# Convolution half of four row blocks' projection moved into the first half of attention

## The edit

For the last four row blocks, the 8 matmuls over `mixC` of each column group are issued in 64 pieces of two during the first 8 heads; the input rows are added to each result, and the sum is stored to a DRAM tensor `xmid`. The tail reads `xmid` in place of the input and does the 8 matmuls over `mixA` alone. The gate is multiplied into the output weights (`fold`, 16 operations on VectorE), so that evacuation no longer multiplies by it. In the tail the squares go to ScalarE, and the end of a block is spread between the column groups of the next. PV of a head's first two pairs is issued in its third step, the four exponential buffers replace three, and the two reciprocals of a head become one. Two of the four loads of output weights start during the convolution.

```diff
+        if i in (5, 6):
+            load(f"wo{i - 5}", wo[i - 5], dr["w_out"][i - 5])
...
-    for c in range(4):
+    for c in range(2, 4):
         load(f"wo{c}", wo[c], dr["w_out"][c])
...
     def emit_norm(it):
-        for j in range(2):
-            P.op(V_, lambda e, j=j: e.reciprocal(...))
...
+        P.op(V_, lambda e: e.reciprocal(r2, sums), [r2], [sums])
+        for q in range(4):
+            P.stt(o[:, q, :], o_bank(q // 2)[:, q % 2, 0:128], r[:, q:q + 1], bias_v[:, g, :], ALU.mult, ALU.add)
...
+    def fold(c, k0):
+        w = wo[c][:, k0:k0 + 4, :]
+        P.tt(V_, w, w, gate_bc[:, c * 512:c * 512 + 512].unsqueeze(1).broadcast_to([128, 4, 512]), ALU.mult)
...
     def x_load(blk):
+        if blk < 4:
+            src = dr["xown"][blk * 128:blk * 128 + 128, :]
+        else:
+            P.final_wait("sync", [f"xm{i}" for i in range(4)])
+            src = dr["xmid"][blk * 128 - 512:blk * 128 - 384, :]
...
     def y_evac(blk, c, b, eng=V_):
-        P.tt(V_, ytmp[:], bank(b), gate_bc[:, cs], ALU.mult)
-        P.tt(V_, x[:, cs], x[:, cs], ytmp[:], ALU.add)
-        P.stt(ytmp[:], x[:, cs], 1.0, x[:, cs], ALU.mult, ALU.mult, accum=ss4[blk % 2][:, c:c + 1])
+        P.tt(V_, x, x, bank(b), ALU.add)
+        if eng == V_:
+            P.stt(ytmp[:], x, 1.0, x, ALU.mult, ALU.mult, accum=acc)
+        else:
+            P.act(ytmp[:], x, AF.Square, accum=acc)
...
+    def early(n, j):
+        c, blk = n // 4, 4 + n % 4
+        for kc in (8 + 2 * j, 9 + 2 * j):
+            y_mm(blk, c, kc, 7, kc == 8, kc == 15)
+        if j == 3:
+            x = xc[n % 4][:]
+            P.tt(V_, x, x, bank(7), ALU.add)
+            P.dma("sync", f"xm{n % 4}", dr["xmid"][blk * 128 - 512:blk * 128 - 384, c * 512:c * 512 + 512], x)
+            if n + 4 < 16:
+                xc_load(n + 4)
...
+    fill0 = [(n, j) for n in range(16) for j in range(4)]
+    first = 9
+    for c, i0 in enumerate((4, 8, 22, 39)):
+        for k in range(4):
+            folds[i0 + k] = (c, 4 * k)
...
         emit_exp(i)
-        if i > 0:
+        if p == 0 and it > 0:
             emit_pv(i - 1)
-            if p == 0:
-                emit_norm(it - 1)
-        if p == 3 and it > 0:
+            emit_norm(it - 1)
+        elif p == 2:
+            emit_pv(i - 2)
+            emit_pv(i - 1)
+        elif p > 2:
+            emit_pv(i - 1)
+        if p == 4 and it > 0:
             emit_turn(it - 1)
+        if i in folds:
+            fold(*folds[i])
...
+        if it < 8:
+            while fill0 and done0 < (i - first) * 64 // (132 - first):
+                early(*fill0.pop(0))
+                done0 += 1
...
+    for c in range(4):
+        for kc in range(7):
+            y_mm(4, c, kc, c, kc == 0, False)
...
     for blk in range(5, 8):
         for c in range(4):
             b = (4 + c) if blk % 2 else c
-            for kc in kcs:
-                y_mm(blk, c, kc, b)
-            y_evac(blk, c, b)
-        for f in y_end(blk):
-            f()
+            for kc in range(8):
+                y_mm(blk, c, kc, b, kc == 0, kc == 7)
+            y_evac(blk, c, b, "scalar")
+            if c == 0:
+                end[0]()
+                end[1]()
+            elif c == 1:
+                end[2]()
+            elif c == 2:
+                end[3]()
+        end = y_end(blk)
```

More of the change, by code:

```diff
@@ L242, in build_program @@
     out = nc.dram_tensor("out", [OWN, D], F32, kind="ExternalOutput").ap()
+    dr["xmid"] = nc.dram_tensor("xmid", [512, D], F32, kind="Internal").ap()
     with ExitStack() as es:
@@ L333, in body @@
     wo = [at(f"wo{i}", [128, 16, 512], BF16, SL[s]) for i, s in enumerate((2, 3, 0, 5))]
-    xo = [at(f"xo{i}", [128, D], F32, o) for i, o in enumerate((SL[6], SL[1], SL[6] + 8192, SL[1] + 8192))]
+    xo = [at(f"xo{i}", [128, D], F32, o) for i, o in enumerate((SL[6], SL[1], SL[8], work0 + 12288, SL[6] + 8192))]
     sqk = [wk(f"sqk{i}", [128, 2, 4, 128], F32, o) for i, o in enumerate((0, 10240))]
@@ L350, in body @@
     sgc = wk("sgc", [128, 1024], F32, 16448)
-    PT = [wk(f"PT{i}", [128, 1024], BF16, 2048 * i) for i in range(3)]
-    on = [wk(f"on{i}", [128, 4, 128], BF16, 6144 + 1024 * i) for i in range(2)]
-    ytmp = wk("ytmp", [128, 512], F32, 8192)
+    PT = [wk(f"PT{i}", [128, 1024], BF16, 2048 * i) for i in range(4)]
+    on = [wk(f"on{i}", [128, 4, 128], BF16, 8192 + 1024 * i) for i in range(2)]
+    ytmp = wk("ytmp", [128, 512], F32, 10240)
+    xc = [wk(f"xc{i}", [128, 512], F32, 12288 + 2048 * i) for i in range(4)]
     def bank(b, n=512):
@@ L771, in body @@
     P.tt(V_, gs, bank(7, 256), gs, ALU.add)
-    P.dma("sync", "fg", fg_sb[:], dr["fg"])
     sm_scale = 1.0 / math.sqrt(128.0)
@@ L786, in emit_exp @@
     def emit_exp(i):
-        P.act(PT[i % 3][:], bank2((i % 2) * 2), AF.Exp, scale=sm_scale, bias=smx[:, 2:3])
+        P.act(PT[i % 4][:], bank2((i % 2) * 2), AF.Exp, scale=sm_scale, bias=smx[:, 2:3])
     def o_bank(j):
@@ L800, in emit_pv @@
             for q in range(4):
-                P.mm(o_bank(q // 2)[:, q % 2, :], PT[i % 3][:, c * 512 + q * 128:c * 512 + q * 128 + 128],
+                P.mm(o_bank(q // 2)[:, q % 2, :], PT[i % 4][:, c * 512 + q * 128:c * 512 + q * 128 + 128],
                      V[:, ch, g, :], False, ch == NCHUNK - 1 and q % 2 == 1,
@@ L807, in emit_norm @@
         r, o = rc[it % 2], on[it % 2]
-        for j in range(2):
[L809 to L813, removed]
+        sums = ps[:, 2048:3072].rearrange("p (j x) -> p j x", j=2)[:, :, 128:259:130]
+        r2 = r[:].rearrange("p (j b) -> p j b", j=2)
+        P.op(V_, lambda e: e.reciprocal(r2, sums), [r2], [sums])
+        for q in range(4):
+            P.stt(o[:, q, :], o_bank(q // 2)[:, q % 2, 0:128], r[:, q:q + 1], bias_v[:, g, :], ALU.mult, ALU.add)
     def emit_turn(it):
@@ L820, in emit_turn, with y_mm, y_evac @@
         P.tt(V_, mixA[:, h, tt * 512:tt * 512 + 512], pt[:, 0:512], sga[tt][:, h, :], ALU.mult)
-    def xbuf(blk):
-        return blk % 2 if blk < 4 else blk - 4
+    def fold(c, k0):
+        w = wo[c][:, k0:k0 + 4, :]
+        P.tt(V_, w, w, gate_bc[:, c * 512:c * 512 + 512].unsqueeze(1).broadcast_to([128, 4, 512]), ALU.mult)
+    xbuf = (0, 1, 0, 1, 2, 3, 0, 4)
     def x_load(blk):
-        P.dma("sync", f"xo{xbuf(blk)}", xo[xbuf(blk)][:], dr["xown"][blk * 128:blk * 128 + 128, :])
-    def y_mm(blk, c, kc, b):
-        src = mixA if kc < 8 else mixC
[L830 to L834, removed]
-        P.tt(V_, ytmp[:], bank(b), gate_bc[:, cs], ALU.mult)
-        P.tt(V_, x[:, cs], x[:, cs], ytmp[:], ALU.add)
-        P.stt(ytmp[:], x[:, cs], 1.0, x[:, cs], ALU.mult, ALU.mult, accum=ss4[blk % 2][:, c:c + 1])
+        if blk < 4:
[3 more added lines that the diff above has]
+            src = dr["xmid"][blk * 128 - 512:blk * 128 - 384, :]
+        P.dma("sync", f"xo{xbuf[blk]}", xo[xbuf[blk]][:], src)
+    def y_mm(blk, c, kc, b, start, stop):
+        src = mixA if kc < 8 else mixC
+        P.mm(bank(b), src[:, kc % 8, blk * 128:blk * 128 + 128], wo[c][:, kc, :], start, stop, stop)
+    def y_evac(blk, c, b, eng=V_):
+        x = xo[xbuf[blk]][:, c * 512:c * 512 + 512]
+        P.tt(V_, x, x, bank(b), ALU.add)
+        acc = ss4[blk % 2][:, c:c + 1]
+        if eng == V_:
+            P.stt(ytmp[:], x, 1.0, x, ALU.mult, ALU.mult, accum=acc)
+        else:
+            P.act(ytmp[:], x, AF.Square, accum=acc)
     def y_end(blk):
-        x = xo[xbuf(blk)]
+        x = xo[xbuf[blk]]
         r = rso[blk % 2]
@@ L853, in c, with xc_load @@
             P.stt(x[:, cs], x[:, cs], r[:, 0:1], fg_sb[:, cs], ALU.mult, ALU.mult)
-            P.dma("sync", f"out{xbuf(blk)}{hf}", out[blk * 128:blk * 128 + 128, cs], x[:, cs])
-            if hf == 1 and blk < 4:
+            P.dma("sync", f"out{xbuf[blk]}{hf}", out[blk * 128:blk * 128 + 128, cs], x[:, cs])
+            if hf == 1 and blk in (0, 1):
                 x_load(blk + 2)
+            if hf == 1 and blk == 2:
+                x_load(6)
         return [a, b, lambda: c(0), lambda: c(1)]
-    kcs = list(range(8, 16)) + list(range(8))
-    fill = [(blk, c, j) for blk in range(4) for c in range(4) for j in range(8)]
+    def xc_load(n):
+        c, blk = n // 4, 4 + n % 4
+        P.dma("sync", f"xc{n % 4}", xc[n % 4][:], dr["xown"][blk * 128:blk * 128 + 128, c * 512:c * 512 + 512])
+    def early(n, j):
+        c, blk = n // 4, 4 + n % 4
+        for kc in (8 + 2 * j, 9 + 2 * j):
[6 more added lines that the diff above has]
+                xc_load(n + 4)
+    kcs = list(range(8, 16)) + list(range(8))
+    fill0 = [(n, j) for n in range(16) for j in range(4)]
+    fill1 = [(blk, c, j) for blk in range(4) for c in range(4) for j in range(8)]
+    first = 9
+    folds = {}
+    for c, i0 in enumerate((4, 8, 22, 39)):
+        for k in range(4):
+            folds[i0 + k] = (c, 4 * k)
     later = {}
+    done0 = 0
+    for n in range(4):
+        xc_load(n)
     emit_s(0)
@@ L868, in body @@
         emit_exp(i)
-        if i > 0:
+        if p == 0 and it > 0:
```

(47 more changed lines are left out.)

## What the kernel has to compute

```python
attn = silu(ga) * latent_attention(q, k, v, kc, vc)     # 1,024 wide
conv = conv_branch(b, cg, hh, gc, conv_w[layer])        # 1,024 wide
y = jnp.concatenate([attn, conv], axis=-1) @ w_out[layer]
x = x + gate[:, None, :] * y
return rms_norm(x, final_norm_g)
```

## Baseline

| what | value |
|---|---|
| time, median of 3 | 1103.71 us (1103.5 to 1104.65) |
| profiled execution: time, span of its slowest core | 1102.39 us, 1100.9 us |
| spans of the 8 cores | 1089.1 to 1100.9 us |
| 760 to 840 us (first half of attention): PE, ScalarE busy, exponentials | 73.84 us, 72.37 us, 72 |
| 840 to 900 us (second half): PE, ScalarE busy, exponentials | 57.71 us, 47.11 us, 45 |
| 1060 to 1080 us (tail): PE, VectorE busy | 20.00 us, 17.03 us |

### One profiled run, no edit

One profiled execution on the slowest core, in us unless ns is written; L12 is line 12 of the kernel. 1 busy time (PEld: TensorE's weight loads), 2 busy tenths in 40 slices (PEclk: granted clock), 3 DMA queues, 4 the chain that ended last, 5 costly groups with the idle time before them and its releaser, 6 DMA issues.

```text
span 1100.9 us, 17627 instructions; the slowest of 8 cores (1089.1 to 1100.9 us)
## 1 busy us (share of the span) xinstructions
PE 929.0 (84%) x6932; PEld 520.8 (47%) x6932; DVE 343.5 (31%) x623; ACT 456.5 (41%) x706; POOL 57.7 (5%) x59
## 2 busy tenths in 40 slices
PE   0009994884799879999999999999999998999995
PEld 0006552542444434444444444656666655565542
DVE  1001211263568465422111222010011233333287
ACT  0001110244556635100000002998988777777300
POOL 1000003200000000011111111000000000000000
PEclk9999996988799989999999999999999999999998
DMA  8999999429443535666655321960002020201311
GB/s 134 169 170 171 168 171 214 115 77 209 135 78 78 114 81 153 113 115 116 115 104 96 70 39 48 168 130 1 2 1 78 1 78 1 78 21 58 154 72 81
DMA packets 12001, 109.40 MB, mean 99 GB/s; under 512 B 1296, under 2 KB 1296, under 8 KB 5008
## 3 DMA queue, kind: packets, MB, share of 16 engines
q0 software_dynamic: 5616, 73.40, 38.2%
q1 hardware_dynamic: 6304, 34.87, 8.7%
HBM read 173.28 MB, written 8.39 MB: 165 GB/s over the span
## 4 chain that ended last, share of the span: by engine, by line
PE 68%; DMA 15%; DVE 8%; issue 4%; ACT 4%; DVEq 0%; POOL 0%; ACTq 0%; POOLq 0%; SPq 0%
PE PS L173 67%; DMA wst<-w_mod 7%; DMA xb<-xT 4%; DMA x<-xq 2%; DVE on L208 1%; DMA tabk<-tab 1%; DVE xo L195 1%; ACT PT L192 1%; DVE ytmp L195 1%; ACT hT L192 1%; PE PS L176 1%; DVE kraw L195 1%; ACT kraw L192 1%; DVE x L195 1%; DVE xo L208 1%
## 5 line engine op out<-in xcount | busy, mean ns | idle before, releaser
L192 ACT ACTIVATE PT<-PS,smx 128x1024 bf16<-128x1024 f32 x272 | 288.5, 1114 | 56.6 <-PE PS L173 56.4
L173 PE MATMUL PS<-hT,wcv 128*128 128x512 bf16 x1024 | 228.9, 378 | 0.0
L173 PEld LDWEIGHTS PS<-V,PT 128*128 128x128 bf16 x2176 | 146.8, 98 | 62.1 <-issue 2.2
L173 PE MATMUL PS<-V,PT 128*128 128x130 bf16 x2176 | 169.3, 221 | 0.4 <-ACT PT L192 0.4
L173 PE MATMUL PS<-qT,KT 128*128 128x512 bf16 x544 | 162.7, 381 | 2.7 <-ACT PT L192 2.5
L173 PEld LDWEIGHTS PS<-hT,wcv 128*128 128x128 bf16 x1024 | 98.4, 97 | 117.5
L173 PE MATMUL PS<-wkv,xb 128*128 128x512 bf16 x384 | 85.2, 383 | 0.0
L173 PE MATMUL PS<-s_bf,wst 128*128 128x2 bf16 x512 | 14.5, 164 | 83.1 <-DMA wst<-w_mod 83.1
L173 PE MATMUL PS<-wo,mixC 128*128 128x512 bf16 x256 | 68.7, 381 | 1.4 <-DVE ytmp L195 0.2
L173 PE MATMUL PS<-wo,mixA 128*128 128x512 bf16 x256 | 68.3, 379 | 0.0
L173 PEld LDWEIGHTS PS<-qT,KT 128*128 128x128 bf16 x544 | 44.4, 97 | 46.2 <-issue 4.3
(11 more groups left out here) (124 smaller groups left out, 856.7 us busy)
## 6 DMA issues: line engine op xcount, KB each, us to landing
wst<-w_mod POOLq DMA_DIRECT2D x8, 2048.0 KB, 34.1
wcv<-w_conv POOLq DMA_DIRECT2D x8, 2048.0 KB, 15.9
xb<-xT POOLq DMA_DIRECT2D x6, 2048.0 KB, 49.5
x<-xq SPq DMA_DIRECT2D x4, 2048.0 KB, 23.9
wgt<-w_gate POOLq DMA_DIRECT2D x8, 1024.0 KB, 17.7
wo<-w_out POOLq DMA_DIRECT2D x4, 2048.0 KB, 36.2
xo<-xown SPq DMA_DIRECT2D x8, 1024.0 KB, 5.2
out<-xo SPq DMA_DIRECT2D x16, 512.0 KB, 2.7
```

Source lines behind the costliest of these rows:

```text
L173: self.op("tensor", lambda e: e.matmul(out, lhsT, rhs, start=start, stop=stop), [out], [lhsT, rhs], signal)
L192: self.op("scalar", lambda e: e.activation(out=out, in_=in_, func=func, **kw), outs, ins)
```

## A guess before measuring

The prediction took ScalarE to pace the first half of attention and TensorE to be full in the second half and tail. Its terms, +4 +3 -7 -28 -5 = -33 us, gave 1071 us, range 1063 to 1081 us.

## Measured

The edit saved 2.6% of the run time.

The changed kernel takes 1076.52 us against 1104.18 us for the kernel before, run beside it: a ratio of 0.9742 with a 95% interval of 0.972 to 0.9764, 27.7 us less. The profiled executions have spans of 1075.2 us (core 4, after) and 1100.9 us (core 6, before).

What follows compares the result with a forecast made beforehand.

Steps and rivals of the forecast that it cites:

- the direction: Whole kernel: faster by over 0.2% with chance 0.95, within 0.2% 0.02, slower 0.03.
- -28 for the matmuls: Tail: 128 matmuls leave it as 64 pieces of two at 0.44 us, none hidden there, -28 us.
- -5 for VectorE's lag: Tail: last row sum's lag of about 7 us behind the last matmuls falls to about 2 us, -5 us.
- Delayed PV and the second half: Second half: scores and projection pieces fill TensorE's wait on the normalisation, about 0.9 us on eight heads, -7 us.
- The pieces in the first half: First half: TensorE's work becomes about 152 us against about 150 us now; with some unevenness, +4 us.
- The folds: First half: new VectorE work, perhaps 2 us each; first eight probably hold back the first head's normalisation once, +3 us.
- The rival that would have ended slower: First half: pieces cost their full 28 us, fold pile-ups delay normalisations and pieces by 12 us, giving 1108 us; slower 0.03.

## Review

### Why the prediction held, and where its terms were off

The forecast was 1071 us with a range of 1063 to 1081; 1076.52 us lies in it, and the direction and most mechanisms hold. The sum came out close in part by luck: the first half missed by 8 us and the second by 4 us in opposite directions. On the slowest cores of the two profiles the time from the start of attention to the end fell by 28.3 us. Runs with parts of the change alone, or with parts put back, separate it by stage: the first half of attention (first exponential to the normalisation of the eighth head), the second half (to the start of the last exponential) and the tail. Before the change these took 151.2, 194.0 and 72.0 us; each step adds to the one above it:

| step | first half | second half | tail | sum |
|---|---|---|---|---|
| PV delayed, alone (148.1, 187.4, 71.9) | -3.1 | -6.6 | -0.1 | -9.8 |
| gate folded, one reciprocal, squares of the tail on ScalarE, its order, early weight loads (145.7, 183.1, 66.5) | -2.4 | -4.3 | -5.4 | -12.1 |
| the 128 matmuls moved from the tail, the queue of folds included (166.6, 183.1, 39.2) | +20.9 | 0.0 | -27.3 | -6.4 |

The main cause of the gain is therefore not the moved matmuls but the shorter waits and the lighter VectorE work, 21.9 of the 28.3 us. The move is the largest rearrangement and yields the least: of 27.3 us taken from the tail, 20.9 us come back in the first half. Of these, 7.1 us are the queue of folds on VectorE, shown by spreading the folds (the first half falls from 166.6 to 159.5 us), and 13.8 us are the pieces' own work on a TensorE that had less usable free time than it seemed. (The shares hold for this order of adding; the move alone, on the kernel before, was not run.)

**The tail, forecast at -28 for the matmuls and -5 for VectorE's lag: right.** With the matmuls put back the tail takes 66.5 us, 27.3 more; with the delayed PV as the only change it takes 71.9 us, another 5.4 more. The last row sum comes 1.9 us after the modelled end of the last matmuls, where about 2 were forecast.

**Delayed PV and the second half, forecast at -7 us: right in mechanism, a term short.** The delay alone gives -6.6 us there. But the second half fell by 10.9 us, and 4.3 us come with the step that takes work from VectorE. The forecast counted the removed gate product for the tail alone. In the second half, too, the next piece waits for bank 7 and PV for the normalisation, which takes 1.42 us from its first reciprocal to its end instead of 1.88. From the kernel with the delay alone to the one with this step too, TensorE's waits there, by the profile, fall from 1.8 us to none on the normalisation and from 2.7 to 1.4 us on VectorE's other work, the evacuation of bank 7 among it: 3.1 of the 4.3 us. No run separates the two. The forecast also gave the delay nothing in the first half, where it was worth 3.1 us.

**The pieces in the first half, forecast at +4 us: too low.** The reasoning was that 136 steps of 0.88 us, the pieces' 28 us and 4 us for zeroing and transposes make 152 us, just the time that this half took, so that the free time would take nearly all of them. With the folds out of the way it takes 159.5 us, 8.3 more than before. Against the 145.7 us of the kernel with the same delay and folds but the matmuls in the tail, the pieces cost 13.8 us; that the half grew by less is owed to the 5.5 us that the other parts saved in it. The step that failed is that the free time would take nearly all of the pieces: the sum of TensorE's work was about right (an estimate from the distances between its starts, where nothing holds it, gives about 151 us), but the sum took every moment as usable, and for some 8 us TensorE stands. The profile shows it busy for 154.80 of these 159.50 us, and that by a modelled measure: it still idles at the start of attention, where the first head takes 21.3 us against about 19.8 for later ones, and shortly at each head, where the scores wait on the exponential.

**The folds, forecast at +3 us: the right mechanism, the wrong victim and size.** A fold takes 2.2 us, as estimated. The forecast had the first eight delay the first normalisation; they wait only for the weights and the gate, ran ahead, and did not, as these lines of the changed kernel show: all eight were done 4.2 us before the first normalisation began.

```profile
684.87 18.62 DVE L195 TENSOR_TENSOR wo<-wo,gate_bc 128x2048 bf16<-128x2048 bf16 x8
707.69 0.18 DVE L813 RECIPROCAL rc<-PS 128x4 f32<-128x4 f32 x1 [4.20 <-PE PS L173]
```

It was the third group of four, issued in the second head, that stood in front of an evacuation and held TensorE for 3.47 us, and after it the fourth, in the third head, for 1.27 us. With the folds spread the first half is 7.1 us shorter. The cost was this large because the wait passed from VectorE to TensorE and then to ScalarE.

In sum the forecast was +7, -7 and -33 us for the three stages; measured were +15.4, -10.9 and -32.8. The misses of 8 and 4 us cancel in part, which is luck. The rival that would have ended slower, pieces at their full 28 us and 12 us of fold delays, was half right about the first half: it paid 20.9 of the 40 us feared for the move.

### What to carry to other kernels

Count free time on an engine by the distance between its starts where nothing blocks it, and then ask which of its idle moments the moved work can use in the engine's order: here the sum of work, about 152 us, was right, and the half still took 159.5 us with the folds spread and 166.6 without, so that it took back 20.9 of the 27.3 us that the tail gave. Bulk work on an engine that looks idle should be issued in grains shorter than the slack of whatever waits behind it in that engine's order; 8.9 us of folds in a row held an evacuation and through it three engines. Where a large change moves the time, put its parts back one by one, by stage: the small parts (an order of PV, fewer operations in an evacuation) gave 21.9 of 28.3 us in the order in which they were added.

### What the runs showed of the hardware

The wait of TensorE behind the four folds in the second head cost more than its own 3.47 us. These stretches of the changed kernel, on core 4, lie just before, in and after the wait (the window, the busy time and instructions of TensorE, its weight loads, VectorE, ScalarE and GpSimd, then the granted clock, the DMA share and GB/s):

```profile
715.00:719.20 4.20, 4.15 (x43) 2.79 (x42) 4.20 (x3) 4.04 (x4) 0.00 (x0) 1.00 0.44 150
719.40:722.80 3.40, 0.06 (x2) 0.00 (x0) 3.39 (x3) 0.99 (x1) 0.00 (x0) 1.00 0.23 77
722.90:726.30 3.40, 3.37 (x14) 1.76 (x15) 0.00 (x0) 1.11 (x1) 0.00 (x0) 0.50 0.20 77
726.70:731.00 4.30, 4.25 (x45) 2.88 (x44) 0.00 (x0) 4.01 (x4) 0.00 (x0) 1.00 0.16 52
```

TensorE was full and at 1.00 (2.4 GHz), stood for 3.47 us, and came back at 0.50 (1.2 GHz): the two score matmuls of 723.74 took 0.85 us to the next start instead of 0.43, and the clock was at 1.00 in the stretch from 726.70. From 722.93 to 726.30 four groups of matmuls took 3.37 us, where they take about 1.74 at 1.00: the lower clock cost an estimated 1.6 us. With the waits of 3.47 and 1.27 us that accounts for some 6.3 of the 7.1 us that spreading the folds gave back. The Trainium skill ("TensorE: Matmul & The Clock Gate", "Wait — 56ns, not 53.3ns?") gives 426.7 ns between starts at N = 512 for the lower level and 215.7 ns for the higher; the trace agrees, with 0.85 and 0.43 us for two. The shorter wait of 1.27 us in the third head left the clock where it was: starts behind it lie 0.43 us apart. A wait of 2.31 us at the start of attention went both ways in the kernel before: in 3.2 us shortly behind it the granted clock was 0.53 on core 6 and 1.00 on core 0, and the first head took 19.9 and 18.5 us.

The other finding is how steady a stage is: the second half took 183.0 to 183.1 us on all eight cores of the changed kernel and 183.0 to 183.1 us on those of the kernel with the folds spread, on another chip (192.3 to 194.0 us in the kernel before), while the start of attention lay between 676 and 699 us on the cores of that kernel with the folds spread. Comparing stages showed effects of half a microsecond a head that the whole time alone would not have placed.
